# Hybrid attention and gating layer: an attention step's products in eight pieces, each behind one dense product

### What is the reference?

```python
for l in range(DEPTH):                                   # DEPTH = 1
    shift, scale, gate = jnp.split(silu(c) @ w_ada[l] + b_ada[l], 3, axis=-1)
    h = rms_norm(x, norm_g[l]) * (1.0 + scale[:, None, :]) + shift[:, None, :]
    z = h @ w_in[l]                                      # 2048 -> 5376
    q, k, v, g_attn, u, v_s, g_sgu = jnp.split(z, splits, axis=-1)
    attn = sliding_window_sink_attention(q, k, v, attn_sinks[l]) * silu(g_attn)
    sgu = chunked_spatial_gating(u, v_s, ...) * silu(g_sgu)
    y = jnp.concatenate([attn, sgu], axis=-1) @ w_out[l] # 2048 -> 2048
    x = x + gate[:, None, :] * y
return rms_norm(x, final_g)
```

### What does the change do?

A step is cut into eight pieces: two of value products (the two for the block before, the two for the block itself), four of one transpose, two of score products (one pair each). Piece n of a step goes behind dense product m of the group, so that the pieces stand singly between consecutive dense products: the first behind m = 2 kc + 1, but no later than m = 23, the last therefore no later than m = 30. Steps that stood behind a group's end (kc = 15) now lie within it. The waits of a step stay with its first value, first transpose and first score piece, its signals with the last of each kind.

```diff
+def pieces(g, m):
+    for k, (sg, kc) in enumerate(STEP_POS):
+        n = m - min(2 * kc + 1, 23)
+        if sg == g and 0 <= n < 8:
+            return k, n
+    return None
...
-            def scores(i):
+            def scores(i, c):
...
+                if c == 0:
+                    if i == 0:
+                        e.wait_ge(dve_cb, 14)
+                        e.wait_ge(dve_su, 8)
+                    else:
+                        e.wait_ge(act_e, 4 * i)
...
-                for c in range(2):
-                    for r in range(2):
-                        rows = slice(64 * r, 64 * r + 64)
-                        m = mm(SC[:, 2 * r + c, :], qT[rows, c0 + c, sl(n)], kdup[rows, g, n * 128:n * 128 + 256],
-                               n > 0, n > 0 or c == 1)
-                m.then_inc(pe_S, 1)
+                for r in range(2):
+                    rows = slice(64 * r, 64 * r + 64)
+                    m = mm(SC[:, 2 * r + c, :], qT[rows, c0 + c, sl(n)], kdup[rows, g, n * 128:n * 128 + 256],
+                           n > 0, n > 0 or c == 1)
+                if c == 1:
+                    m.then_inc(pe_S, 1)
-            def turn(i):
-                e.wait_ge(act_n, 4 * i + 4)
-                if i >= 1:
-                    e.wait_ge(dve_pt, 2 * i)
-                for k in range(4):
-                    t = e.transpose(out=PT[:, k, :], in_=P[:, i % 3, k, 0:128], identity=ident)
-                t.then_inc(pe_T, 1)
+            def turn(i, k):
+                if k == 0:
+                    e.wait_ge(act_n, 4 * i + 4)
+                    if i >= 1:
+                        e.wait_ge(dve_pt, 2 * i)
+                t = e.transpose(out=PT[:, k, :], in_=P[:, i % 3, k, 0:128], identity=ident)
+                if k == 3:
+                    t.then_inc(pe_T, 1)
...
-            def attend(s):
-                if 0 <= s - 3:
-                    values(s - 3)
-                if 0 <= s - 2 < NU:
-                    turn(s - 2)
-                if s < NU:
-                    scores(s)
+            def attend(s, n):
+                if n < 2 and 0 <= s - 3:
+                    values(s - 3, n)
+                if 2 <= n < 6 and 0 <= s - 2 < NU:
+                    turn(s - 2, n - 2)
+                if n >= 6 and s < NU:
+                    scores(s, n - 6)
...
-                for k in steps(g, kc == 15):
-                    if kc == STEP_POS[k][1]:
-                        attend(k)
...
+            def between(g, m):
+                piece = pieces(g, m)
+                if piece is not None:
+                    attend(*piece)
...
                     for h in range(2):
                         m = mm(bank(2 * pr(g) + h), w[:, kc, sl(j)], hT[:, kc, 128 + h * 512:640 + h * 512],
                                kc == 0, kc == 15)
+                        between(g, 2 * kc + h)
```

More of the change, by code:

```diff
@@ L994, in turn @@
-            def turn(i):
-                e.wait_ge(act_n, 4 * i + 4)
-                if i >= 1:
-                    e.wait_ge(dve_pt, 2 * i)
-                for k in range(4):
-                    t = e.transpose(out=PT[:, k, :], in_=P[:, i % 3, k, 0:128], identity=ident)
-                t.then_inc(pe_T, 1)
-            def values(i):
+                if c == 0:
[4 more added lines that the diff above has]
+                        e.wait_ge(act_e, 4 * i)
+                    if n == 0:
+                        for b in range(2):
+                            mm(SC[:, 2 * b:2 * b + 2], ident, neg0.unsqueeze(1).broadcast_to([128, 2, 256]), True, False)
@@ L1003, in values @@
+            def values(i, kb):
                 ghp, n = unit(i)
                 g = ghp // 2
[L1005 to L1011, removed]
@@ L1012, in values @@
-                m.then_inc(pe_PV, 1)
-            def attend(s):
-                if 0 <= s - 3:
-                    values(s - 3)
-                if 0 <= s - 2 < NU:
-                    turn(s - 2)
-                if s < NU:
-                    scores(s)
+                if kb == 0:
+                    e.wait_ge(dve_pt, 2 * i + 2)
+                    if i >= 1:
+                        e.wait_ge(dve_at, i)
+                src = (PTp, PTc)[kb]
+                for r in range(2):
+                    m = mm(PV[64 * r:64 * r + 64, :], V[:, n + kb, 64 * g:64 * g + 64],
+                           src[:, i % 2, 2 * r:2 * r + 2].rearrange("p a b -> p (a b)"), kb == 0, kb == 1)
@@ L1022, in terms @@
+                if kb == 1:
+                    m.then_inc(pe_PV, 1)
+            def attend(s, n):
[5 more added lines that the diff above has]
+                    scores(s, n - 6)
             def terms():
@@ L1147, in _ @@
                                 m = mm(bank(2 * pr(g) + t), aT[:, kc, 0:128], w[:, kc], kc == 0, kc == 15)
+                                between(g, k0 + kc + t * (k1 - k0))
                                 if t == 0 and kc < 15:
@@ L1158, in _ @@
                             m = mm(bank(2 * pr(g) + t), aT[:, kc, sl(b)], w[:, kc], kc == 0, kc == 15)
+                            between(g, 16 * t + kc)
                             if t == 0 and kc < 15:
```

### What does the profiler show before the change?

How to read it: one execution, slowest core, us unless ns; L and a number is a source line. 1 busy time by engine, 2 the same in 40 slices (tenths; PEclk the granted TensorE clock), 3 DMA queues, 4 the chain that set the end, 5 groups by cost and what they waited for, 6 DMA issues and landing times.

```text
span 565.5 us, 9105 instructions; the slowest of 8 cores (557.6 to 565.5 us)
## 1 busy us (share of the span) xinstructions
PE 499.5 (88%) x2954; PEld 235.1 (42%) x2954; DVE 277.5 (49%) x521; ACT 190.0 (34%) x539; POOL 135.7 (24%) x154
## 2 busy tenths in 40 slices
PE   0336799789999997799999999999999999999992
PEld 0333444334444474344444444444444444444440
DVE  2343315544000027354644756576678847765553
ACT  1565450010000024165652334254654354122221
POOL 6121700000000023002000220300002625576671
PEclk9995799979999999999999999999999999999997
DMA  8999999999999969999999677499942950653314
GB/s 234 239 259 235 162 152 160 152 162 153 160 154 136 136 93 175 172 154 160 154 165 131 83 112 105 57 155 162 159 67 85 184 180 2 233 213 150 149 75 149
DMA packets 61761, 85.06 MB, mean 150 GB/s; under 512 B 1466, under 2 KB 57874, under 8 KB 58388
## 3 DMA queue, kind: packets, MB, share of 16 engines
q0 software_dynamic: 55920, 55.58, 71.9%
q1 hardware_dynamic: 4612, 28.33, 14.2%
q10 hardware_dynamic: 1184, 0.57, 0.5%
HBM read 131.66 MB, written 8.39 MB: 248 GB/s over the span
## 4 chain that ended last, share of the span: by engine, by line
PE 71%; DMA 9%; DVE 7%; issue 4%; ACT 4%; POOL 2%; another core or an unknown queue 1%; DVEq 0%; ACTq 0%; POOLq 0%; SPq 0%
PE pp L878 69%; DMA aT<-x 4%; DMA ring<-w_in 4%; ACT sb_P L576 1%; DMA hTa<-ln_g 1%; PE pp L999 1%; DVE tnha L627 1%; ACT vn L495 1%; DVE aT L624 1%; DVE pp L751 1%; DVE sb_nmax L759 1%; DVE sb_lnst L824 1%; ACT tnha L597 1%; DVE mrow L627 0%
## 5 line engine op out<-in xcount | busy, mean ns | idle before, releaser
L878 PE MATMUL pp<-hTa,ring 128*128 128x512 bf16 x768 | 175.0, 383 | 8.8 <-DMA ring<-w_in 5.3
L878 PEld LDWEIGHTS pp<-hTa,ring 128*128 128x128 bf16 x768 | 73.7, 99 | 103.1 <-issue 23.8
L878 PE MATMUL pp<-ring,aT 128*128 128x512 bf16 x512 | 113.3, 379 | 1.8 <-DVE mrow L627 1.3
L878 PEld LDWEIGHTS pp<-ring,aT 128*128 128x128 bf16 x512 | 49.1, 98 | 60.6 <-issue 4.2
L567 ACT ACTIVATE sb_P<-sb_P,sb_rden 128x128 bf16<-128x128 bf16 x128 | 40.9, 390 | 91.6 <-DVE sb_rden L766 91.6
L878 PE MATMUL pp<-ring,hTa 128*128 128x512 bf16 x256 | 57.6, 379 | 0.0
L576 ACT ACTIVATE sb_P<-pp,sb_nmax 128x129 bf16<-128x129 f32 x128 | 45.5, 370 | 29.9 <-DVE sb_nmax L759 29.9
L473 POOL TENSOR_TENSOR hTa<-hTa 128x512 f32<-128x512 f32 x31 | 50.9, 1661 | 13.3 <-DMA hTa<-x 9.5
L612 ACT ACTIVATE cacta<-hTa 128x512 bf16<-128x512 f32 x32 | 20.2, 631 | 65.5 <-POOL hTa L473 63.1
L878 PEld LDWEIGHTS pp<-ring,hTa 128*128 128x128 bf16 x256 | 24.2, 98 | 31.6 <-issue 4.5
L357 POOL DMA_DIRECT2D ring<-w_ada x9 | 11.9, 1327 | 88.6 <-PE pp L878 88.2
(11 more groups left out here) (137 smaller groups left out, 536.0 us busy)
## 6 DMA issues: line engine op xcount, KB each, us to landing
ring<-w_ada POOLq DMA_DIRECT2D x9, 2048.0 KB, 42.2
ring<-w_in POOLq DMA_DIRECT2D x5, 2048.0 KB, 52.7
aT<-x SPq DMA_DIRECT2D x9, 1024.0 KB, 10.7
ring<-w_out POOLq DMA_DIRECT2D x4, 2048.0 KB, 23.6
hTa<-x SPq DMA_DIRECT2D x8, 1024.0 KB, 5.3
y<-hTa SPq DMA_DIRECT2D x7, 1024.0 KB, 4.1
ring<-w_in POOLq DMA_DIRECT2D x12, 512.0 KB, 46.1
vn<-w_ada POOLq DMA_DIRECT2D x3, 2048.0 KB, 52.9
```

Of the source, the lines that this page charges most:

```text
L878: return e.matmul(out, lhsT=lhs, rhs=rhs, start=start, stop=stop)
```

### How fast was the old version?

| | |
|---|---|
| time, median of 3 runs | 568.93 us (568.69 to 569.0) |
| profiled execution: its own time, span of its slowest core | 567.05 us, 565.5 us |
| TensorE busy (share of the span) | 499.5 us (88%) |
| VectorE, ScalarE, GpSimd busy | 277.5, 190.0, 135.7 us |
| chain that ended last, TensorE's share | 71% |
| TensorE waits between 240 and 490 us, all releasers | 0.7 + 0.6 + 0.5 + 0.4 us |
| a dense product of 512 columns, mean duration of one | 379 ns |
| a score product, a value product, a transpose: median of one | 274, 273 to 297, 219 ns |

### Faster or slower?

The kernel now needs 6.2% more time.

The changed kernel takes 604.88 us (603.0 to 607.45) against 568.96 us: ratio 1.062 [1.059, 1.065], about 36 us slower. The range forecast was 575 to 588 us.

What follows compares the result with a forecast made beforehand. TensorE was taken as the bound from about 240 us to the last groups; 568.9 us before plus 12.5 us for more passages between array shapes, with waits giving nothing back, made about 581.5 us, range 575 to 588.

Steps and rivals of the forecast that it cites:

- The term for splitting: In each of 32 steps, eight passages between array shapes instead of four: +0.39 us a step, +12.5 us over all.
- the one on the waits: Steps from behind a group's end start 8 products earlier: some tenths of a microsecond in VectorE waits, as little saved.
- The clock: From about 240 us on, TensorE was taken at full granted clock; nothing in the sum for a fall.
- The rival in the prediction: Gap on leaving half-array shapes vanishes beside dense products: a step costs 1.07 us, kernel ends near 566 us; faster given 0.05.

### Why the prediction had the direction and missed the size

**The cause.** The change made the kernel 36 us slower, 568.96 to 604.88 us, by two things. Splitting the value and score products cost about 14 us: each of 32 steps went from 1.08 to 1.53 us of TensorE's time. Placing the steps before the end of their group cost about 17 to 21 us: 15.4 us of new waits on the profiled core and, behind some of them, 3.6 to 5.4 us at the lower clock. With an unbroken row of products at the new, earlier place the kernel was 17 us slower; with the eight single pieces at the old place, going on into the next group, it was 19 us slower, of which about 4 us were waits and clock of its own kind. Early place (17 us) and splitting (14.4 us) make 31 us; the other 4 are the waits (15.4 us against 13.3) and the clock (5.4 us against 3.6), which were larger with the pieces than with the row.

**The term for splitting was right.** The prediction read from the unbroken step of the kernel before that TensorE loses 0.10 us whenever it passes between a half-array shape (64 of the 128 rows or columns) and the full array, that single pieces make eight such passages a step instead of four, and put 12.5 us on it. The trace after shows 0.45 us more for a step, so about 0.11 us for each of the four added passages, and 14.4 us in all. It also held that transposes, which use the full array, pay nothing: with only the transposes laid singly between dense products a step took 1.09 us. The Trainium skill, "TensorEngine Tiling (Array Packing)", section "Key Properties", says that changing the tiling mode drains the engine, while changing the tile within a mode does not. The traces agree: a gap of about 0.10 us is there at each change of shape, with the next weight load beginning only with its own product; and there is none of that size between the two pairs of value products where they stand together, whose starts are 0.13 us apart for some 0.11 us of streaming.

**The step that failed was the one on the waits.** The prediction said that the steps that stood behind a group's end start 8 products earlier, which "may cost some tenths of a microsecond". The new waits were 15.4 us. The prediction gave no working for its figure: it read that VectorE had idle time (10.27 us busy of 20) and that TensorE hardly waited, and took no time at which a copy ends and is used. The distance that counts is from the end of a group to the next step's value products, since VectorE works through its instructions in a fixed order: statistics and normalisation of the finished group first, then the attention step's work, whose last part is the copy that the value products read. That takes 6.5 us from the first statistics to the start of the copy, before and after alike. TensorE used to come for the copy 7.8 us behind the statistics' start and now comes 5.1 us behind it: eight dense products (1.7 us) fewer lie between, and the products of the step itself (1.1 us) no longer stand behind the group's end. Before, 0.9 us lay between the copy's end (362.54) and its use (363.45); after, the product started 0.26 us behind the copy's end (351.27 to 351.53), so about 0.65 us of the 0.9 were to spare. TensorE comes 2.76 us earlier (7.83 less 5.07), and 2.76 less 0.65 is the wait of 2.1 us. It is 0.8 to 1.1 us where a gate row (16 narrow products of about 1 us) lies between. Eight such waits in and just behind groups 27 to 34 made 13.3 of the 15.6 us on that copy. VectorE's idle share of half said nothing of this; the copy's end against its use, in the timelines of the kernel before, would have.

**That VectorE's order was the link is shown, and also that it can't be mended by that alone.** When VectorE did the step's work before the group's end, those eight waits vanished, and the early unbroken row cost 4 us instead of 17. With the single pieces, though, the change was still 29 us slower: the normalisation came later, and the gate rows that need its banks waited 2.6 to 2.9 us three times on the profiled core. The Trainium skill, "TensorE: Matmul & The Clock Gate", section "Architectural detail: the array is 16× 32×32, not 1× 128×128", calls VectorE's queue strictly first in, first out. The trace of the changed kernel agrees: the transposes that VectorE was to copy had been through since about 343.0 us and the scores since 343.9, yet it stood idle until the group's end (statistics at 344.37) and made the copy at 350.86, behind the statistics and the normalisation.

**The clock was left out of the sum.** The prediction had TensorE at the full clock and put nothing on a fall. TensorE had 2.4 GHz on all cores from 240 to 540 us before. After, it fell to 1.2 GHz two or three times on each core, which cost 3.6 to 5.4 us. All falls in this stretch, in every kernel profiled, came at a wait of 1.8 us or more or within 2 us behind it; the kernels whose longest wait there was 1.3 to 1.6 us on any core had none. A wait's length alone did not decide it: each core of the changed kernel had five waits of 2.0 to 2.1 us and fell behind two or three of them. That the waits brought the falls is read from this and from the order in time; no run changed the clock alone.

**The rival in the prediction fell.** It said that the gap on leaving a half-array shape would vanish beside dense products, which are long enough to cover a weight load. A step would then have cost 1.07 us, and it cost 1.53: 0.32 us from a dense product's start to the pair behind it, and 0.22 to 0.23 us for a pair that should stream in about 0.11. The dense product covered no load of the pair: that load began 0.30 us behind the dense product's start, where dense products alone start every 0.216 us.

**What stays open.** Where the steps started at the old place but spread over the next products, with all pieces single or the transposes alone, there were still 2 to 5 us of new waits, for VectorE's gating and mixing results (`tnha`, `mrow`); these were read from the traces and not taken apart by a run. Nor did a run find an order of VectorE's work that serves both the copies and the normalisation in time with the single pieces.

### What carries over to other kernels?

Before moving work of one engine across a point that another engine serves in a fixed order, take from the timeline when that engine ends what the moved work needs, and when it is used: that difference, 0.9 us here and some 0.65 after the hand-over, is the slack, not the idle share. Small products of another array shape are best kept in one row, since the passages between shapes cost and the small products hide nothing; the full-array transposes cost nothing more between dense products. Where single waits of TensorE come near 2 us, a sum should have a second term for the clock: here it was 2 to 5 us beside 2 to 15 us of new waits.

### What did the runs show of the hardware?

- A passage between a half-array shape and the full array cost 0.10 to 0.11 us on entering and about as much on leaving, next to a dense product of 512 columns too; across it the next weight load did not run ahead. Between two full-array products of 512 and 128 columns there was none (0.22 and 0.06 us from start to start).
- At or behind some waits of TensorE of 1.8 to 2.9 us the granted clock fell to 0.50, and most such falls lost about 1.8 us. Waits of the same length on another core or in another group had no such fall: in one kernel the wait of 2.06 us was followed by a fall on five cores and not on the other three, which fell behind a later one of 1.77 us.
